# Hybrid decoder layer: score units of both heads, the cache's K cast in DRAM and loaded transposed, w_out cast ahead in DRAM

### What is the reference?

```python
z = rms_norm(x, norm_g) @ w_in                 # 2048 -> 7168
q, k, v, ga, u, vc, gb = split(z)              # each 1024 wide; q, k rotated
# A: 16 heads x 64; keys at distances 0, d, .., window of (128,1), (512,4), (2048,16);
#    three softmaxes merged by their denominators; decode rows read cache_k, cache_v
# B: per chunk of 128 positions and channel group g: u * (tril(w_s[g]) @ layer_norm(gelu(vc)) + b_s[g])
a = o_attn * silu(ga)
c = o_chunk * silu(gb)
y = rms_norm(x + concat([a, c]) @ w_out, final_g)
# outputs: y of prompt and sample, k and v of the last 2048 positions, new k, v, vc rows of the sample
```

### What does the change do?

- The tiles of the first eight blocks are put in another order, and their input is prepared earlier; two staging buffers for V instead of three.
- A score unit covers both heads of a pair: one weight load serves twice the columns, and the accumulators take four PSUM banks instead of two. Units and sample scores share two banks, gate tiles have two, and the sample's value matmuls write into the gate bank that is idle.
- VectorE copies each gate tile out of PSUM before ScalarE works on it.
- GpSimd casts the rows of the cache's K that are used from f32 to bf16, DRAM to DRAM, during the first stage (`PC`), and w_out during the channel branch and after (`PW`). SyncE loads K with a transposing DMA; the transposes on TensorE and their copies by VectorE are gone. w_out is then read as bf16.
- The masks, the first gate weights and the first cache loads are issued inside the query projection (`PG`) instead of behind it.

```diff
-    out += [nat(n, p) for n in (4, 5) for p in (0, 1)]
-    out += [nat(n, 2) for n in range(6)]
-    out += [nat(n, p) for n in (6, 7) for p in (0, 1, 2)]
-    out += [nat(n, 3) for n in range(8)]
+    out = [nat(n, 0) for n in range(4)]
+    out += [t for n in range(4) for t in (nat(n + 4, 0), nat(n, 1))]
+    out += [t for n in range(4) for t in (nat(n, 2), nat(n + 4, 1))]
+    out += [nat(n, 2) for n in range(4, 8)] + [nat(n, 3) for n in range(8)]
     out += [nat(n, p) for n in range(8, 20) for p in range(4)]
...
+        if FIRST_MID <= k and (k - FIRST_MID) % 9 == 0 and (k - FIRST_MID) // 9 < 8:
+            ev.append(('PC', (k - FIRST_MID) // 9))
+        if k >= FIRST_OF_P[4] and (k - FIRST_OF_P[4]) % 7 == 0 and (k - FIRST_OF_P[4]) // 7 < 8:
+            ev.append(('PW', (k - FIRST_OF_P[4]) // 7))
+        if k == LAST_OF_P[7] + 4:
+            ev.append(('PG', 0))
+        if k == LAST_OF_P[8] + 1:
+            ev.append(('PG', 1))
+        if k == NT - 1:
+            ev.append(('PG', 2))
...
+            ev.append(('QZ', h + 1))
         ev.append(('QK', u))
+        if ns < 32 and u >= 4 + 4.65 * ns and ns - np_ < 2:
+            ev.append(('SQ', ns))
+            su.append(u)
+            ns += 1
+        if made < len(late) and late[made][0] <= u:
+            ev.append(('GY', late[made][1]))
+            made += 1
...
-        if h >= 1 and i == 0 and h < 15:
-            ev.append(('QZ', h + 1))
+        if np_ < ns and u >= su[np_] + 2 and 2 <= gpos % 16 <= 11:
+            ev.append(('SP', np_, gpos // 16))
+            np_ += 1
+            if np_ % 2 == 0 and np_ // 2 + 1 < 16:
+                ev.append(('CL', np_ // 2 + 1))
...
+    woscr = nc.dram_tensor("woscr", [D, D], BF16, kind="Internal").ap()
     vscr = nc.dram_tensor("vscr", [3072, 8 * 192], BF16, kind="Internal").ap()
 
     w_in_v = w_in.rearrange("(j p) c -> p j c", p=128)
-    w_out_v = w_out.rearrange("(j p) c -> p j c", p=128)
+    w_out_v = woscr.rearrange("(j p) c -> p j c", p=128)
...
 
         def gbank(g):
-            return ps[:, (4 + g % 2) * 512:(4 + g % 2) * 512 + GTILES[g][3]]
+            return ps[:, (6 + g % 2) * 512:(6 + g % 2) * 512 + GTILES[g][3]]
...
+        def sample_out(it):
+
+            c = (6 + (SP_TILE[it] + 1) % 2) * 512
+            return ps[:, c:c + 8], ps[:, c + 8:c + 16]
 
         def gpiece(g):
             kind, c, t0, nt = GTILES[g]
...
+            i = u % 20
+            if i < 4:
+                return [(sl(4 * i + s, 128, 16), sl(4 * i + s, 64, 16), 128 * s, 64) for s in range(4)]
+            if i == 4:
+                return [(slice(1920, 2048), slice(0, 128), 0, 128), (slice(2944, 3072), slice(896, 1024), 256, 128)]
+            if i < 12:
+                m = i - 5
+                return [(slice(2048 + 128 * m, 2176 + 128 * m), slice(128 * m, 128 * m + 256), 0, 256)]
+            r = i % 4
+            if i < 16:
+                return [(sl(2048 + r, 128, 4), sl(r, 256, 4), 0, 256)]
...
                     for kt, qs, c, nq in unit_scores(u):
-                        ins = E.matmul(out=ps_unit(u)[:, c:c + nq], lhsT=KT[:, hp, kt], rhs=QZ[:, e, qs], start=True, stop=True)
+                        ins = E.matmul(out=ps_unit(u)[:, c:c + 2 * nq].rearrange("p (e q) -> p e q", e=2), lhsT=KT[:, hp, kt], rhs=QZ[hp % 2][:, :, qs], start=True, stop=True)
...
                     E.wait_ge(s_pt, u + 1)
-                    for n, (vt, pc, oc) in enumerate(unit_values(u)):
-                        ins = E.matmul(out=XY[:, oc], lhsT=Vt[:, vt, 64 * e:64 * e + 128], rhs=PTf[u % 3][:, pc], start=(u % 10 == 0 and n < 2), stop=False, skip_group_check=True)
+                    for e in range(2):
+                        for n, (vt, pc, oc) in enumerate(unit_values(u, e)):
+                            ins = E.matmul(out=XY[:, e, oc], lhsT=Vt[:, vt, 64 * e:64 * e + 128], rhs=PTf[u % 3][:, pc], start=(u % 20 == 0 and n < 2), stop=False, skip_group_check=True)
...
                     if j0 == 0:
                         E.wait_ge(s_wg[w % 3], 16 * (w // 3 + 1))
                         if g >= 2:
-                            E.wait_ge(s_gf, g - 1)
+                            E.wait_ge(s_gx, g - 1)
+                        if SP_BEFORE[g] is not None:
+                            E.wait_ge(s_sos, SP_BEFORE[g] + 1)
                     for j in range(j0, j1):
                         ins = E.matmul(out=gbank(g), lhsT=WG[w % 3][:, j, cs:cs + 128], rhs=xnT[:, j, t0:t0 + nt], start=(j == 0), stop=(j == 15))
                     if j1 == 16:
                         ins.then_inc(s_g, 1)
...
-                    for m in range(8):
-                        ins = E.transpose(out=pkt[:, m, :], in_=Kc[qi % 2][:, m, 128 * sub:128 * sub + 128], identity=ident)
-                    ins.then_inc(s_strs, 1)
-                elif ev[0] == 'SS' and ev[2] == 2:
+                elif ev[0] == 'SQ':
                     it = ev[1]
                     b, hp = it // 2 % 4, it // 8 * 2 + it % 2
...
+                    E.wait_ge(s_kc[it // 2 % 2], 16 * (it // 4 + 1))
+                    E.wait_ge(s_qs, 11)
+                    n = SLOT_OF['SQ', it]
+                    if n >= 2:
+                        E.wait_ge(s_exp, n - 1)
                     for m in range(8):
-                        E.matmul(out=pSs[s][:, m, :], lhsT=KTc[s][:, m, :], rhs=QsBD[:, b, hp, :], start=True, stop=True)
...
-                    b, hp = it // 2 % 4, it // 8 * 2 + it % 2
+                        E.matmul(out=ps_sample(it)[:, m, :], lhsT=KTq[it // 2 % 2][:, it % 2, 128 * m:128 * m + 128], rhs=QsBD[:, b, hp, :], start=True, stop=True)
+                    E.matmul(out=ps_sample(it)[:, 8, :], lhsT=KTsP[:, hp, :], rhs=QsBD[:, b, hp, :], start=True, stop=True).then_inc(s_qk, 1)
+                elif ev[0] == 'SP':
+                    it, g = ev[1], ev[2]
+                    hp = it // 8 * 2 + it % 2
                     qi, sub, s = it // 2, it % 2, it % 2
+                    pN, pD = sample_out(it)
                     E.wait_ge(s_sm, it + 1)
                     E.wait_ge(s_vc[qi % 2], 32 * (qi // 2 + 1))
-                    if it >= 2:
-                        E.wait_ge(s_sos, it - 1)
+                    if it >= 1:
+                        E.wait_ge(s_sos, it)
+                    if g >= 1:
...
                     for m in range(8):
-                        E.matmul(out=pNs[s], lhsT=Vc[qi % 2][:, m, 128 * sub:128 * sub + 128], rhs=PTs[s][:, m, :], start=(m == 0), stop=False)
...
+                elif ev[0] == 'XC':
+                    hp = ev[1]
+                    E.wait_ge(s_pv, 20 * (hp + 1))
+                    if hp >= 1:
+                        E.wait_ge(s_fm, 4 * hp)
+                    E.activation(out=XYc[0], in_=XY[:, 0, :], func=AF.Copy).then_inc(s_xc, 1)
...
-                    x = gx[g % 2][:, 0:nt]
-                    E.wait_ge(s_g, g + 1)
-                    if g >= 2:
-                        E.wait_ge(s_gf, g - 1)
-                    E.activation(out=x, in_=gbank(g), func=AF.Exp, scale=-1.0).then_inc(s_gex, 1)
+                    x = gx[:, 0:nt]
+                    E.wait_ge(s_gx, g + 1)
+                    if g >= 1:
+                        E.wait_ge(s_gf, g)
+                    E.activation(out=x, in_=gc[:, 0:nt], func=AF.Exp, scale=-1.0).then_inc(s_gex, 1)
                     E.wait_ge(s_gex, 3 * g + 1)
                     E.activation(out=x, in_=x, func=AF.Ln, bias=1.0).then_inc(s_gex, 1)
                     E.wait_ge(s_gex, 3 * g + 2)
                     E.activation(out=x, in_=x, func=AF.Exp, scale=-1.0).then_inc(s_gex, 1)
...
+                    hp = ev[1]
+                    E.wait_ge(s_pv, 20 * (hp + 1))
+                    if hp >= 1:
+                        E.wait_ge(s_fm, 4 * hp)
+                    E.tensor_copy(out=XYc[1], in_=XY[:, 1, :]).then_inc(s_yc, 1)
+                elif ev[0] == 'GE':
+                    g = ev[1]
+                    nt = GTILES[g][3]
+                    E.wait_ge(s_g, g + 1)
+                    if g >= 1:
+                        E.wait_ge(s_gf, g)
+                    E.tensor_copy(out=gc[:, 0:nt], in_=gbank(g)).then_inc(s_gx, 1)
...
+                elif ev[0] == 'GY':
+                    g = ev[1]
+                    nt = GTILES[g][3]
+                    E.wait_ge(s_gex, 3 * g + 3)
+                    if g >= 3:
+                        E.wait_ge(s_gm, g - 2)
+                    E.tensor_tensor(out=gy[g % 3][:, 0:nt], in0=gc[:, 0:nt], in1=gx[:, 0:nt], op=ALU.mult).then_inc(s_gf, 1)
...
+        def load_cache_kt(E, qi):
+            cs = slice(256 * (qi // 4), 256 * (qi // 4) + 256)
+            E.dma_start_transpose(out=KTq[qi % 2], in_=kscr[qi % 4, :, cs]).then_inc(s_kc[qi % 2], 16)
+
+        def cast_cache(E, b, part):
+            if part == 0:
+                E.dma_start(out=kscr[b, 0:512, :].rearrange("(r i) c -> r i c", r=4), in_=ck[b, 1536:2048, :].rearrange("(i r) c -> r i c", r=4)).then_inc(s_pck, 16)
+            else:
```

(107 more changed lines are left out.)

296 lines of the change are left out of this document (118 added, 178 removed).

### What did one profiled run look like?

The page is one execution under the profiler, slowest core; times in us unless marked ns, Lnnn a source line. Parts: engine busy times, 40 slices in busy tenths (PEclk is TensorE's granted clock), DMA queues, the critical chain, the costliest instruction groups (busy, mean ns, idle before and its releaser), DMA issues.

```text
span 1215.0 us, 20635 instructions; the slowest of 8 cores (1202.4 to 1215.0 us)
## 1 busy us (share of the span) xinstructions
PE 1021.3 (84%) x6807; PEld 592.2 (49%) x6872; DVE 559.8 (46%) x915; ACT 457.1 (38%) x791; POOL 291.5 (24%) x305
## 2 busy tenths in 40 slices
PE   0459998999999898789999268889897797889996
PEld 0125444555554343345644146667675575644442
DVE  1237322565665601684166325555655454314343
ACT  2225332445453233442122125645555455521211
POOL 1114111222345611231033402423423322100000
PEclk9879999999999999899999669989999999899998
DMA  9777223233352399009800787899988977223332
GB/s 221 138 141 146 76 75 106 77 132 129 124 171 91 67 214 165 3 1 151 137 1 1 90 105 111 135 138 141 141 123 121 144 131 124 61 105 139 139 143 74
DMA packets 134950, 137.63 MB, mean 113 GB/s; under 512 B 42928, under 2 KB 122032, under 8 KB 129424
## 3 DMA queue, kind: packets, MB, share of 16 engines
q0 software_dynamic: 74320, 55.50, 34.9%
q1 hardware_dynamic: 60528, 80.82, 21.8%
HBM read 165.18 MB, written 26.54 MB: 158 GB/s over the span
## 4 chain that ended last, share of the span: by engine, by line
PE 62%; DMA 17%; DVE 7%; issue 7%; ACT 5%; POOL 1%; DVEq 0%; ACTq 0%; SPq 0%; POOLq 0%
PE ps L607 30%; PE ps L741 10%; PE ps L680 5%; DMA arena<-w_in 4%; PE ps L605 4%; PE ps L653 4%; DMA arena<-vscr 3%; PE ps L669 3%; DMA arena<-cv 3%; DMA v_own<-arena 2%; PE ps L591 1%; ACT arena L839 1%; DMA arena<-ck 1%; PE ps L617 1%; DMA arena<-b_s 1%
## 5 line engine op out<-in xcount | busy, mean ns | idle before, releaser
L607 PE MATMUL ps<-arena 128*128 128x512 bf16 (+1 forms) x2122 | 489.9, 385 | 64.9 <-DVE arena L900 32.5
L607 PEld LDWEIGHTS ps<-arena 128*128 128x128 bf16 (+1 forms) x2176 | 210.0, 99 | 311.9 <-issue 82.2
L1120 POOL TENSOR_TENSOR arena<-arena 128x512 f32<-128x512 f32 (+1 forms) x68 | 100.8, 1483 | 324.5 <-ACT arena L783 324.5
L680 PE MATMUL ps<-arena 128*128 128x344 bf16 (+1 forms) x768 | 151.2, 327 | 21.4 <-DMA arena<-w_in 13.3
L839 ACT ACTIVATE arena<-ps 128x512 bf16<-128x512 f32 x160 | 94.5, 593 | 158.0 <-PE ps L653 157.6
L921 DVE TENSOR_TENSOR arena<-arena 128x256 f32<-128x256 f32 (+1 forms) x68 | 68.1, 1001 | 150.2 <-ACT arena L783 149.0
L741 PE MATMUL ps<-arena 128*128 128x512 bf16 (+1 forms) x565 | 125.1, 382 | 5.3 <-DVE arena L1062 4.8
L1017 DVE TENSOR_TENSOR arena<-arena 128x512 bf16<-128x512 bf16 x160 | 76.7, 481 | 106.2 <-ACT arena L839 105.5
L653 PE MATMUL ps<-arena 128*128 128x64 bf16 (+2 forms) x592 | 104.7, 307 | 4.2 <-DVE arena L993 3.4
L680 PEld LDWEIGHTS ps<-arena 128*128 128x128 bf16 x768 | 80.5, 106 | 51.8 <-issue 24.3
L669 PE MATMUL ps<-arena 128*128 128x128 bf16 (+2 forms) x736 | 86.3, 264 | 21.9 <-DMA arena<-vscr 12.4
(11 more groups left out here) (108 smaller groups left out, 984.7 us busy)
## 6 DMA issues: line engine op xcount, KB each, us to landing
arena<-w_in POOLq DMA_DIRECT2D x10, 2048.0 KB, 25.2
arena<-x_halo SPq DMA_DIRECT2D x16, 1024.0 KB, 7.8
arena<-x_own SPq DMA_DIRECT2D x16, 1024.0 KB, 5.4
vscr<-arena SPq DMA_DIRECT2D x48, 192.0 KB, 2.3
arena<-w_in POOLq DMA_DIRECT2D x8, 1024.0 KB, 17.8
arena<-ck POOLq DMA_DIRECT2D x32, 256.0 KB, 8.9
arena<-cv POOLq DMA_DIRECT2D x32, 256.0 KB, 10.9
y_own<-arena SPq DMA_DIRECT2D x8, 1024.0 KB, 4.3
```

Source lines behind the costliest of these rows:

```text
L607: ins = E.matmul(out=nbank(k)[0:nt, :], lhsT=xnT[:, j, t0:t0 + nt], rhs=W[:, j, :], start=(j == 0), stop=(j == 15))
L680: ins = E.matmul(out=gbank(g), lhsT=WG[w % 3][:, j, cs:cs + 128], rhs=xnT[:, j, t0:t0 + nt], start=(j == 0), stop=(j == 15))
L1120: E.tensor_tensor(out=rt_.rearrange("p (h f) -> p h f", h=8)[0:nt], in0=raw_.rearrange("p (h f) -> p h f", h=8)[0:nt], in1=C, op=ALU.mult) ...
```

### How long did it take before?

| what | value |
|---|---|
| median of 3 runs | 1225.57 us (1213.87 to 1337.8) |
| profiled execution, own time | 1216.86 us |
| span of the profiled core (slowest of 8) | 1215.0 us |
| TensorE matmul busy / weight loads busy | 1021.3 us (84%) / 592.2 us (49%) |
| VectorE / ScalarE / GpSimd busy | 559.8 us (46%) / 457.1 us (38%) / 291.5 us (24%) |
| software DMA queue (GpSimd's) | 74320 packets, 55.50 MB, 34.9% of 16 engines' span |
| hardware DMA queue (SyncE's) | 60528 packets, 80.82 MB, 21.8% |
| cache K loads | 32 of 256 KB (as written), 8.9 us from issue to landing |
| w_out loads | 13 of 512 KB, 10.8 us; 6 of 256 KB, 8.6 us |

### What was predicted before the run?

In the attention stage no single engine was taken as full; weight-load counts were taken as TensorE's cost. Savings of 27 + 30 + 20 = 77 us, less 20 for new waits, left 57: 1163 us predicted, range 1118 to 1222.

### Faster or slower?

The kernel now needs 1.2% less time.

| | before | changed kernel |
|---|---|---|
| median | 1225.57 us | 1206.18 us (1203.12 at the lowest) |
| ratio of undisturbed runs, 95% interval | 1 | 0.9876 (0.9835 to 0.9916) |
| spans of the eight cores, profiled execution | 1202.4 to 1215.0 us | 1186.8 to 1205.0 us |
| first matmul of the channel projection, median core | 538.6 us | 557.5 us |
| first score to first output matmul, median core | 391.7 us | 362.5 us |

In some executions the cores of one die show a lower granted clock and take some per cent longer (1293.15 and 1337.8 us of the kernel before, 1258.45 us of the changed one), so the ratio compares the other executions, whose median before is 1218.05 us.

A forecast was written before the change was run, and what follows sets the result against it.

The forecast's parts named there:

- transposes of the cache's K gone from TensorE: Attention stage: 256 cache transposes go, each priced as a weight load of 107 ns, saving 27 us.
- score matmuls halved: Attention stage: units of both heads halve 592 score matmuls; 296 loads at 135 ns are 40 us, 30 kept.
- waits for loads in the attention stage gone: First 50 us of attention: gate weights and cache loads issued inside the query projection save about 20 us.
- new waits for VectorE and ScalarE: Attention stage: gate-tile copies, value matmuls sharing gate banks and accumulators drained at one point take back 20 us.
- start of the channel projection (new tile order, casts): Reordered start: a few us gained, set against slower loads beside the casts.
- the casts of K: Casts go into stretches with DMA shares of 0.35 and 0.10, so they were charged nothing.
- The casts of w_out: Covered by the same claim for casts: stretches with DMA shares of 0.35 and 0.10, charged nothing.
- feared slow transposing loads: Attention: 16 loads must each land within about 20 us; at 28 us, time about 1275 us; slower overall 0.15.

### Why was the prediction wrong on the size?

Forecast were 1163 us, 57 below the kernel before; measured were 1206.2 us, a ratio of 0.988, about 15 us. The direction was right, and the time lies inside the stated range of 1118 to 1222 us, which reached up to the kernel before; but the sum was wrong in its largest terms. The terms beside what the profiled executions show (us, mean of the eight cores; a minus is a loss):

| term | forecast | measured |
|---|---|---|
| transposes of the cache's K gone from TensorE | 27 | 17 |
| score matmuls halved | 30 | 1 |
| waits for loads in the attention stage gone | 20 | 37 |
| new waits for VectorE and ScalarE | -20 | -19 |
| value matmuls, gate tiles, the sample's matmuls | no term | -7 |
| start of the channel projection (new tile order, casts) | 0 | -17 |
| the rest | no term | -1 |
| sum | 57 | 11 |

The main cause of the small gain is a saving that did not exist, 30 us on the score matmuls, and a cost that was set to nothing, the casts of K, which make the attention start 17 us later in spite of the new tile order. The last line is 11 and not 15 us because it comes from one profiled execution of each kernel.

1. **The casts of K were charged nothing and cost some 30 us when added alone.** The prediction put them into stretches where the DMA engines are busy 0.35 and 0.10 of the time. But the last two of the eight are issued at 414 and 443 us, among the loads of the weight pieces of the channel branch, where the DMA engines are already at 0.97. One of these pieces took 68 us to land instead of 31, and TensorE waited for it for 8 to 27 us by core. Added alone to the kernel before, where nothing reads the copy, the casts made it 2.6% longer, 32 us, and delayed the channel projection by 34 us: 9 in the first stage and 25 in the stretch with the weight pieces. Issued every 6 tiles instead of every 9, ahead of those loads, they left no wait for weights; the channel projection came 18 us earlier and the changed kernel took 1188.4 us beside 1215.0 for the kernel before. What failed is reading the mean share of a long stretch for work that reaches beyond its end, beside a transfer that TensorE waits for. The casts of w_out, charged nothing too, show no cost: from the channel projection to the first score it is 141.6 us instead of 140.8.

2. **Halving the score matmuls saved 1 us, not 30.** The prediction priced a score matmul by the mean duration of its weight load, 135 ns. The time between the starts of rows says otherwise: 512 columns of queries 16 elements apart took 1.00 us as 8 matmuls and 0.95 us as 4, and all score matmuls of a core 77.1 us before and 76.4 after. With the queries read one after another (the scores are then of other queries) the same 4 matmuls and loads took 0.28 us, all scores 44 us, and the kernel 1182.8 us beside 1215.0; with the keys read one after another, and the queries as they were, a unit kept 0.93 us. So the dilated units, whose keys and queries lie 4 or 16 positions apart, pay for the step of the moving operand (the queries, which stream through TensorE), per column, and both heads in one matmul are as many columns as before. The Trainium skill says in "SBUF — State Buffer" (section "Door 1: The DMA port swizzle") that accesses to one 16-byte line run at full bandwidth from two hits per line on, and that crossing to a new line costs. For a step of 32 bytes the trace agrees in direction, 0.95 against 0.28 us.

3. **The transposes were worth 17 us, not 27.** Again the duration of the load (107 ns) was taken for its cost. 8 transposes with their loads took 0.49 us of TensorE's timeline, 61 ns each; all of them summed to 16.8 us on the profiled core. For a stream of loads and matmuls of 128 columns the Trainium skill gives about 81 ns per matmul in "TensorE: Matmul & The Clock Gate", section "Back-to-back issue gap"; this trace shows less, and the measurement decides.

4. **The waits for loads gave back more than forecast, and mostly not for the reason given.** The prediction gave 20 us to issuing gate weights and cache loads earlier. The kernel before waited in the attention stage 18 to 28 us by core for gate weights and the cache's K, and another 9 to 15 us for V and the cache's V; the changed kernel waits for no DMA there. Yet with the loads issued late again the stage became only 6.4 us longer, 368.9 against 362.5 us, and 5 to 9 us of waiting came back. That the rest goes with K's leaving GpSimd's queue for the transposing loads on SyncE is likely, but that part was not run by itself.

5. **The new waits were foreseen, and their size was right.** Waits of TensorE that are not for a DMA grew from 43.1 to 61.6 us in the stage, and 20 were charged: 16.3 us for VectorE's copies of gate tiles before the sample's value matmuls and 21 us for ScalarE before scores are new (core 1), and the waits for the copies of the transposes (8.9 us before, core 4) and for the sample's masks (11.7) went. These waits also eat what TensorE saves: with the queries read one after another, 32 us less of score matmuls, the stage shrank by 20 us and idle time rose from 53 to 67 us.

6. **The start.** The prediction set the gain of the new tile order against slower loads beside the casts. It gained more: the first matmul on the sample tokens comes at 391.7 us (median core), 6 us earlier than in the kernel before and 15 earlier than in the kernel before with the casts added. That this is the new order and the earlier input is a difference between kernels, as neither was run alone; a third staging buffer for V, with the casts early, gave nothing: 1191.9 us, no better than without.

The value matmuls cost 4 us more than before, as many as there were; no run shows why. The feared slow transposing loads did not come: they landed 7.7 us after issue (core 1), where 20 would have done.

### What carries over to other kernels?

Before a transfer is moved to an idle stretch, mark where the stretch ends and which transfer that an engine waits for follows in the same queue. Price a matmul by the time between the starts of consecutive rows, not by the duration of its weight load, which can hide behind other matmuls. Before matmuls are merged to save loads, look at the step of the moving operand: if it is large, the order of the data can be worth more than the number of instructions, here 32 us of TensorE's time against 1.

### What did the runs show of the hardware?

- A moving operand of bf16 at a step of 16 elements took 0.95 us per 512 columns, at a step of 4 elements 0.43 us, and at step 1 0.22 us. By the Trainium skill ("SBUF — State Buffer", section "Door 1: The DMA port swizzle") a step of 8 bytes, two hits per line, would still be free; here it doubled the price, and the measurement decides. In the changed kernel, core 1, a unit of step 4 and one of step 1:

```profile
824.83 0.61 PE L684 MATMUL ps<-arena 128*128 128x512 bf16 x1
825.26 0.78 PE L714 MATMUL ps<-arena 128*128 128x352 bf16 x4
```

```profile
809.62 0.38 PE L684 MATMUL ps<-arena 128*128 128x512 bf16 x1
809.84 0.89 PE L714 MATMUL ps<-arena 128*128 128x344 bf16 x5
```

- A pair of load and matmul of 64 columns took 0.42 us / 8 = 53 ns at full clock where its results go to every eighth element, and 0.24 us / 8 = 30 ns where they go to consecutive ones. No run changes the step of the results alone, so that it is the cause is not shown. First the 8 value matmuls of such a unit in the run with queries at step 1 (core 1), then those of a unit with consecutive results in the changed kernel, which end with the score matmul at 809.62 us shown above:

```profile
879.87 0.61 PE L701 MATMUL ps<-arena 128*128 128x64 bf16 x8
880.29 0.41 PE L684 MATMUL ps<-arena 128*128 128x512 bf16 x1
```

```profile
809.38 0.40 PE L701 MATMUL ps<-arena 128*128 128x64 bf16 x8
```

- VectorE's products of two bf16 tiles are slower while GpSimd computes. In the changed kernel, core 1, four products of GpSimd (L1241) run from 808.6 to 814.0 us; two mask products of VectorE (L1066) take 1.83 us together there and 0.42 us each elsewhere, the sample's mask (L1093) 1.25 us instead of 0.19. Over the stage, ten mask products lie within GpSimd's products and take 1.14 us in the median, and the 118 that lie apart 0.43 at most; VectorE's copy of a gate tile (L1062) takes 0.51 us in either case:

```profile
800.56 0.42 DVE L1066 TENSOR_TENSOR arena<-arena 128x512 bf16<-128x512 bf16 x1 [0.38 <-ACT arena L868]
...
800.90 0.19 DVE L1093 TENSOR_TENSOR arena<-arena 128x72 bf16<-128x72 bf16 x1
...
808.50 1.83 DVE L1066 TENSOR_TENSOR arena<-arena 128x512 bf16<-128x512 bf16 x2 [0.55 <-ACT arena L868]
...
808.59 5.44 POOL L1241 TENSOR_TENSOR arena<-arena 64x512 bf16<-64x512 f32 x4
...
810.26 1.25 DVE L1093 TENSOR_TENSOR arena<-arena 128x72 bf16<-128x72 bf16 x1
...
814.78 0.38 PE L684 MATMUL ps<-arena 128*128 128x512 bf16 x1 [2.79 <-ACT arena L868]
```

  TensorE then waits 2.79 us for the exponential, which waits behind a gate tile that VectorE copied late. No run took GpSimd's products away, so what they cost in all is open.
